# K's sums of squares on ScalarE's accumulator, three small stores moved up, and a reordered prologue and dt chain

**Profile.** How to read it: one execution, slowest core, us unless ns; L and a number is a source line. 1 busy time by engine, 2 the same in 40 slices (tenths; PEclk the granted TensorE clock), 3 DMA queues, 4 the chain that set the end, 5 groups by cost and what they waited for, 6 DMA issues and landing times. The chain is left out here.

```text
span 1105.1 us, 18130 instructions; the slowest of 8 cores (1090.1 to 1105.1 us)
## 1 busy us (share of the span) xinstructions
PE 949.3 (86%) x7063; PEld 905.8 (82%) x7063; DVE 562.4 (51%) x1218; ACT 381.9 (35%) x641; POOL 169.1 (15%) x194
## 2 busy tenths in 40 slices
PE   3677688999999899698999999899999997833788
PEld 1455688899999899698999999899999997723768
DVE  3655646746764676634454544354545454304673
ACT  4542423413341333323343333343333446301411
POOL 0212000000000000133324142322322222000100
PEclk9878899999999999899999999999999998755699
DMA  7700132231332221404232130402121214019632
GB/s 192 209 1 1 54 78 76 91 93 30 87 97 64 73 56 36 141 31 142 54 113 65 51 114 15 120 27 90 36 86 44 81 46 137 15 41 272 204 110 76
DMA packets 64580, 92.48 MB, mean 84 GB/s; under 512 B 10735, under 2 KB 57759, under 8 KB 61024
## 3 DMA queue, kind: packets, MB, share of 16 engines
q1 hardware_dynamic: 59528, 90.63, 28.0%
q10 hardware_dynamic: 4968, 0.70, 0.4%
HBM read 80.39 MB, written 19.85 MB: 91 GB/s over the span
## 5 line engine op out<-in xcount | busy, mean ns | idle before, releaser
L968 PE MATMUL bank<-p_K_hi,p_w_hi 128*128 128x258 f32 (+5 forms) x592 | 187.7, 317 | 29.4 <-DVE p_K_lo L1213 22.8
L968 PE MATMUL bank<-p_w_hi,p_K_hi 128*128 128x256 f32 (+1 forms) x704 | 205.8, 292 | 0.0
L968 PE MATMUL bank<-p_w_hi,p_K_lo 128*128 128x256 f32 (+1 forms) x704 | 200.2, 284 | 0.0
L968 PE MATMUL bank<-p_w_lo,p_K_hi 128*128 128x256 f32 (+1 forms) x704 | 200.0, 284 | 0.0
L968 PE MATMUL bank<-p_K_hi,p_w_lo 128*128 128x258 f32 (+5 forms) x592 | 183.7, 310 | 0.0
L968 PE MATMUL bank<-p_K_lo,p_w_hi 128*128 128x258 f32 (+5 forms) x592 | 183.5, 310 | 0.0
L968 PEld LDWEIGHTS bank<-p_K_hi,p_w_hi 128*128 128x128 f32 (+1 forms) x592 | 112.6, 190 | 35.2 <-DVE p_K_lo L1213 18.4
L968 PEld LDWEIGHTS bank<-p_w_hi,p_K_hi 128*128 128x128 f32 (+1 forms) x704 | 132.2, 188 | 0.5
L968 PEld LDWEIGHTS bank<-p_w_lo,p_K_hi 128*128 128x128 f32 (+1 forms) x704 | 132.4, 188 | 0.0
L968 PEld LDWEIGHTS bank<-p_w_hi,p_K_lo 128*128 128x128 f32 (+1 forms) x704 | 132.2, 188 | 0.0
L968 PEld LDWEIGHTS bank<-p_K_hi,p_w_lo 128*128 128x128 f32 (+1 forms) x592 | 112.2, 190 | 3.1 <-issue 1.2
(11 more groups left out here) (295 smaller groups left out, 1797.3 us busy)
## 6 DMA issues: line engine op xcount, KB each, us to landing
p_w_raw<-w_slabs SPq DMA_DIRECT2D x26, 1024.0 KB, 6.2
p_table<-bias SPq DMA_DIRECT2D x16, 545.5 KB, 5.2
e_w_lo_raw<-w_outT SPq DMA_DIRECT2D x8, 1024.0 KB, 9.4
p_K_lo_raw<-xT SPq DMA_DIRECT2D x3, 1536.0 KB, 20.3
bias<-rows SPq DMA_DIRECT2D x8, 384.0 KB
p_F_lo_raw<-xT SPq DMA_DIRECT2D x2, 1408.0 KB, 19.9
bias<-rows SPq DMA_DIRECT2D x8, 321.0 KB
p_table<-bias SPq DMA_DIRECT2D x16, 160.0 KB, 5.1
```

The lines of the kernel that those rows point to most:

```text
L968: last = pe.matmul(out, left, right, start=k == 0 and i == 0, stop=k == KT - 1 and i == 2)
```

**Old kernel.**

| what | value |
|---|---|
| time, median of 3 (lowest to highest) | 1110.14 us (1109.03 to 1111.75) |
| the profiled execution: time, span of its slowest core | 1106.83 us, 1105.1 us |
| TensorE busy | 949.3 us (86%) |
| VectorE busy | 562.4 us (51%) |
| ScalarE busy | 381.9 us (35%) |
| GpSimd busy | 169.1 us (15%) |
| copy of K out of the bank by ScalarE (L642) | 88 of 366 ns |
| TensorE busy from 700 to 900 us | 195.2 us, granted clock 0.97 |
| TensorE busy from 45 to 120 us | 53.0 us, granted clock 0.82 |
| TensorE busy from 960 to 1007 us | 17.5 us, granted clock 0.50 |

**Reference program.**

```python
h = rmsnorm(x, norm_w)
q, k, v, g, z, xbc, dt_raw = split(h @ w_in)          # 1024 columns each, xbc 1536, dt 16
q = rmsnorm(q.reshape(heads), q_norm_w)               # over 64 columns of a head
k = rmsnorm(k.reshape(heads), k_norm_w)               # mean(k*k) over 64 columns, + EPS, ** -0.5
o = dilated_attention(q, k, v, rel_bias)              # windows (128,1), (512,4), (2048,16)
xc = silu(causal_conv4(xbc))
y, state = ssd(xc, softplus(dt_raw + dt_bias), a_log) # chunks of 128 tokens
a = o * silu(g)
s = rmsnorm(y * silu(z), ssd_norm_w)
out = x + concat([a, s]) @ w_out
```

**Modification.** Four things change. The sums of squares of K are made by two ScalarE activations per unit (Square with an accumulator, one per head, out of the bank), where GpSimd's squares and VectorE's reductions were. The stores of tails, xs and q_own are issued inside the unit loop. In the prologue each reduction of squares but the first two stands behind the low part of the load before it, and the dt products wait for one slice of the low part at a time. In the tail the widening of e_cols stands behind the dt chain and the products with g.

```diff
@@ store of small results, SyncE @@
+                if u - 6 == pair_last[0]:
+                    sp.wait_ge(tail_taken, 2 * X_TILES)
+                    sp.dma_start(io["tails"], tail[:, :, :, :]).then_inc(tail_stored, 16)
+                    sp.wait_ge(x_kept, 2 * X_TILES)
+                    sp.dma_start(scr["xs"], xs_sb[:, :]).then_inc(xs_stored, 16)
+                if u - 6 == pair_last[KT - 2]:
+                    sp.wait_ge(q_own_kept, KT)
+                    sp.dma_start(scr["q_own"].rearrange("(m p) o -> p m o", p=P), q_own[:, :, :]).then_inc(q_own_stored, 16)
...
-            sp.wait_ge(tail_taken, 2 * X_TILES)
-            sp.dma_start(io["tails"], tail[:, :, :, :]).then_inc(tail_stored, 16)
...
-            sp.wait_ge(q_own_kept, KT)
-            sp.dma_start(scr["q_own"].rearrange("(m p) o -> p m o", p=P), q_own[:, :, :]).then_inc(q_own_stored, 16)
             sp.wait_ge(q_own_stored, 16)
-            sp.wait_ge(x_kept, 2 * X_TILES)
-            sp.dma_start(scr["xs"], xs_sb[:, :]).then_inc(xs_stored, 16)
@@ take_k, ScalarE @@
                                scale=rcol[0:rows, tile_column(unit["t"]):tile_column(unit["t"]) + 1]).then_inc(k_taken, 1)
+                if unit["t"] % 2 == 0 and n >= 1:
+                    act.wait_ge(k_mean, n)
+                for h in range(2):
+                    act.wait_ge(k_squares, 2 * kv_no[u] + h)
+                    act.activation(ksq[0:rows, h, 0:HD], bank_at[u][0:rows, h * HD:(h + 1) * HD], ACTF.Square,
+                                   scale=rcol[0:rows, tile_column(unit["t"]):tile_column(unit["t"]) + 1],
+                                   accum_out=ksum[0:rows, 2 * (unit["t"] % 2) + h:2 * (unit["t"] % 2) + h + 1]).then_inc(k_squares, 1)
@@ GpSimd @@
-                pool.wait_ge(k_taken, kv_no[batch["end"]] + 1)
-                if n >= 1:
-                    pool.wait_ge(k_sum, n)
-                part = kraw[0:rows, n % 2, 0:count, :]
-                pool.tensor_tensor(ksq[0:rows, 0:count, :], part, part, ALU.mult).then_inc(k_sq, 1)
@@ products, TensorE @@
-                    pe.wait_ge(low, KT * (GROUPS[unit["g"]]["needs"] + 1))
+                    needs = GROUPS[unit["g"]]["needs"]
+                    if not (unit["kind"] == "dt"):
+                        pe.wait_ge(low, KT * (needs + 1))
...
                 for k in range(KT):
+                    if unit["kind"] == "dt":
+                        pe.wait_ge(low, KT * needs + k + 1)
@@ mean_k, VectorE @@
-                dve.wait_ge(k_sq, n + 1)
-                if n >= 1:
-                    dve.wait_ge(k_mean, n)
-                dve.tensor_reduce(ksum[0:rows, 0:2 * count], ksq[0:rows, 0:count, :].rearrange("p j (h e) -> p (j h) e", e=HD), axis=AX.X, op=ALU.add).then_inc(k_sum, 1)
-                dve.wait_ge(k_sum, n + 1)
+                dve.wait_ge(k_squares, 2 * kv_no[batch["end"]] + 2)
@@ prologue, VectorE @@
             low_w(1)
+            reduce_x(1)
             for L in range(1, NL):
                 mean_x_(L - 1)
-                reduce_x(L)
                 low_x(L)
+                if L + 1 < NL:
+                    reduce_x(L + 1)
                 take_rstd(L - 1)
@@ tail, VectorE @@
             dve.tensor_scalar(small[:, 6:7], small[:, 5:6], 1.0, None, ALU.add).then_inc(log_ready, 1)
-            dve.wait_ge(loaded_q, 16)
-            dve.tensor_copy(wide[:, 0:KT, :], spread(cols[:, 0:KT], P)).then_inc(widened, 1)
             dve.wait_ge(logged, 1)
...
                 dve.tensor_tensor(at(mix[:, 0, 0:1]), turn_banks[i][:, :].rearrange("p (m j) -> p m j", j=P), at(gT[:, 0, 0:1]), ALU.mult).then_inc(a_ready, 1)
+            dve.wait_ge(loaded_q, 16)
+            dve.tensor_copy(wide[:, 0:KT, :], spread(cols[:, 0:KT], P)).then_inc(widened, 1)
             dve.wait_ge(summed, 1)
```

More of the change, by code:

```diff
@@ L367, in project @@
         stage_stored = [sem(f"stage_stored{b}") for b in range(2)]
-        k_taken, v_taken, k_sq, k_sum, k_mean, k_root, k_scaled, k_turned, k_high, k_out, k_low = (
-            sem(f"k_{n}") for n in ("taken", "v_taken", "sq", "sum", "mean", "root", "scaled", "turned", "high", "out", "low"))
+        k_taken, v_taken, k_squares, k_mean, k_root, k_scaled, k_turned, k_high, k_out, k_low = (
+            sem(f"k_{n}") for n in ("taken", "v_taken", "squares", "mean", "root", "scaled", "turned", "high", "out", "low"))
         mask_in, table_in, table_masked = sem("mask_in"), [sem(f"table_in{b}") for b in range(2)], sem("table_masked")
@@ L844, in root_q_ @@
                 pool.tensor_copy(wide_q[0:rows, 0:count * P].rearrange("t (b c) -> t b c", c=HD), spread(root_q[0:rows, 0:2 * count], HD)).then_inc(q_wide, 1)
-            def square_k(batch):
-                n, rows, count = batch["n"], batch["rows"], len(batch["ts"])
-                pool.wait_ge(k_taken, kv_no[batch["end"]] + 1)
-                if n >= 1:
-                    pool.wait_ge(k_sum, n)
-                part = kraw[0:rows, n % 2, 0:count, :]
-                pool.tensor_tensor(ksq[0:rows, 0:count, :], part, part, ALU.mult).then_inc(k_sq, 1)
             def root_k(batch):
@@ L899, in _ @@
                         keep(m)
-                if u in batch_at:
-                    square_k(batch_at[u])
                 if u - 3 in q_no:
```

**Estimate beforehand.** The prediction took TensorE to bound most of the kernel (busy 86% of the span). From 1110.1 us it took 8.5 (seam), 4 (dt chain) and 6 (prologue), and added 1.5 (K's squares): 1093 us, range 1085 to 1103.

**Effect.** Faster: a run takes 1.4% less time than it did.

The changed kernel takes 1095.94 us (median), the kernel before, timed beside it, 1109.59 us. The ratio is 0.9864, with a 95% interval from 0.983 to 0.9898: 1.4% faster.

What follows compares the result with a forecast made beforehand.

Steps and rivals of the forecast that it cites:

- K's squares: K and V stage: 176 small ScalarE activations, perhaps 45 us, replace VectorE's reductions and GpSimd's squares; a loss of 1.5 us.
- Seam: Between the two programs: with earlier stores the tail waits for the store of o alone and starts 8.5 us sooner.
- Dt chain in the tail: First part of the tail: VectorE's logarithm no longer stands behind the copy of e_cols; a gain of 4 us.
- Prologue: Start of the kernel: a fifth of TensorE's waits for the low parts (22.8 and 7.2 us) goes, 6 us.
- strongest rival: Most of 88 units: ScalarE held by VectorE's mean, TensorE waits 0.25 us each, 22 us; 1114 us; chance of slower 0.05.

**Why the prediction was right in its sum and wrong in two of its terms.**

1093 us were forecast and 1095.94 us measured, inside the range from 1085 to 1103 us. But two of its four terms were badly mis-sized: the gain of the prologue came out 20 us larger than forecast and the loss from K's squares 17 us larger. That the two errors nearly cancelled was luck.

**The main cause of the outcome.** Against the kernel before, the gains are the prologue, the seam and the tail. The prologue is about 26 us shorter in the median over the cores, by the start of ScalarE's cast of the second full weight slab (the mark: 106.5 to 80.9 us). The seam, from the last store of o to the tail's first load, went from 11.0 to 4.7 us in the median (12.9 to 4.7 us on the slowest core), and the tail from 113.1 to 109.0 us in the median. ScalarE's squares of K gave some 19 us back: the K stage, from the first to the last copy of K out of a bank, went from 433.7 to 452.2 us. With the squares back on GpSimd the kernel took 1081.1 us, ratio 0.969; with them on ScalarE but two buffers for the sums it took 1080.5 us, ratio 0.968. The changed kernel's ratio is 0.986. What it loses is thus in the main one wait, of ScalarE for VectorE's mean of the batch before, which a second buffer takes away.

**Seam: forecast 8.5 us, measured 8.2 us on the slowest core.** The forecast was that the tail would wait for the store of o alone, and it does; the seam's length of 4.7 us is the same in all eight cores. Before, the cores spent 10.0 to 12.9 us there, so a forecast from the slowest core alone overstates it for the others.

**Dt chain in the tail: forecast 4 us; the whole tail is 4.1 us shorter in the median (5.2 us on the slowest core).** The copy of e_cols held VectorE from 999.44 to 1005.76 us. Now the chain resumes 0.87 us after the logarithm's input is ready (6.24 us before), and the copy costs its 0.69 us later, as forecast. TensorE's wait for the factors that the chain makes fell by 4.5 us (6.1 to 1.6 us). No run put the tail's order or the three stores back alone, so these two terms are read from the traces only.

**Prologue: forecast 6 us, measured about 26 us. This step failed.** The forecast took a fifth of TensorE's 30 us of waits for the low parts of x, since part of those waits was put down to x's transfer and ScalarE's preparation. The other engines' waits in the kernel before (core 2, 20 to 110 us) would have told more. VectorE stood 31.2 us for the turned roots, the reciprocal roots of the mean squares that TensorE transposes, in six waits of up to 6.9 us, and ScalarE stood 30.7 us for VectorE's reductions. All three engines waited in turn for each other, at 16 us per load of x, while TensorE was busy for a third of one such stretch (5.2 of 15 us from 45 to 60 us). The waits for x's transfer were two of ScalarE, 4.0 us together, both before 35 us, and from 60 to 106 us the DMA share was 0.00. Of the 16 us VectorE's own work was 9.4 us; the rest was its wait for the turned root, and the change removed nearly all of it at every turn: 16 us per load became 9.5 us. Run apart, the moved reductions brought the mark from 106.5 to 89.8 us and the waits per slice to 85.6 us; together they brought it to 80.9 us. TensorE's own waits shrank by 19.2 us (30.0 to 10.8), three times the forecast by itself.

**K's squares: forecast a loss of 1.5 us, measured 18.5 us in the K stage (433.7 to 452.2 us in the median). This step failed too.** The load on ScalarE was sized somewhat low, 45 us against 59 us measured (158.3 to 217.5 us of busy time), but that is not what cost most. What was wrong was the reading that a wait of ScalarE for VectorE's mean would hardly reach TensorE. ScalarE stood 77 us for that mean on core 2, and with a second buffer, which takes the wait away and leaves the load, the stage was 15.3 us shorter in the median (436.9 us). The prediction named that wait as its strongest rival, with 22 us in all; so the rival was right in its mechanism and near in its size. It was not right in its form, 0.25 us on each unit: some 7 of the 10.7 us of TensorE's added idle time stand in four waits of about 4.1 us for probabilities. The forecast saw little idle time of TensorE in the stage and took that to mean that there was little to lose. Idle time that is missing bounds what can be gained, not what a new wait can add.

**What stays open.** Between one core of the changed kernel and one core with two buffers, 6.4 us of the 17.1 us are longer busy time of TensorE. Read in 150 equal slices of the stage, the granted clock weighted by busy time is 0.963 against 0.973, which makes some 4.4 us of it (an estimate); the other 2 us, and the 3 us by which the stage with two buffers is longer than with the squares on GpSimd, were not followed. The 2.4 us between the last K copy and the last store of o on the slowest core is 0.8 us in the medians (76.6 to 77.3 us) and was not followed.

**What to carry to other kernels.**

Moving work to an idle engine also moves that engine's waits: where the new work writes one buffer that another, in-order engine must read first, everything behind it stands in that engine's queue, and a second buffer of 16 bytes per partition was worth 1.8 points here (ratio 0.986 against 0.968). Where several engines each wait for the next in every turn of a loop, add up the turn (16 us here) and set it against the own work of its busiest engine (9.4 us), not against one engine's waits; two repairs of one loop do not add up. Split a bundle of changes by stages in the trace before judging it: on the slowest core, 15 us less in all were 22.7 us less before the K stage and 13.4 us less in the seam and the tail, against 18.7 us more in the K stage and 2.4 us more behind it.

**What the runs showed of the hardware that was not expected.**

- A ScalarE square of 64 columns out of a bank with an accumulator is two instructions, 313 ns and 193 ns, and pairs follow each other every 0.43 us (603.17 and 603.60 us). A copy of twice the columns takes 367 ns. The Trainium skill, ScalarE: Activation LUTs, section What ACT_TABLE_LOAD costs, gives 186 ns + 0.833 ns per column and about 93 ns for each pointer operand, by which a square of 64 columns with a pointer scale is an estimated 332 ns. The trace's 313 ns is 6% below that.
- The seam has the same length, 4.71 to 4.75 us from the issue of the last store to the first load of the next program, in all 40 cores of the five kernels in which that store stands alone.
- TensorE's granted clock follows the loop in the prologue: 0.69 from 45 to 60 us, with 5.2 us of work in it; after the change the same stretch held 12.5 us of work at 0.77, and the next 20 us ran at 1.00, its level of 2.4 GHz, where 0.80 was granted before.
- TensorE's clock fell after a single wait. In the K stage of the changed kernel (core 2) the granted clock was 1.00 from 709 to 712 us; then came a wait of 4.13 us for probabilities, which ended at 716.50 us, and from 718 to 724 us TensorE was busy all the time at 0.50, its level of 1.2 GHz.
